# Attention stage of a streaming encoder: identity products for masks, index weights, order of the selection, split of the values

**Profile.** The page is one execution under the profiler, slowest core; times in us unless marked ns, Lnnn a source line. Parts: engine busy times, 40 slices in busy tenths (PEclk is TensorE's granted clock), DMA queues, the critical chain, the costliest instruction groups (busy, mean ns, idle before and its releaser), DMA issues. The chain is left out here.

```text
span 1447.7 us, 25014 instructions
## 1 busy us (share of the span) xinstructions
PE 1296.1 (90%) x11138; PEld 1234.4 (85%) x11138; DVE 834.1 (58%) x891; ACT 508.6 (35%) x536; POOL 53.8 (4%) x43
## 2 busy tenths in 40 slices
PE   4799999999789999977997587899999975999998
PEld 2699999977689999977885586799999965999998
DVE  4766633667636664349566684666763337667333
ACT  2443332532335333232453322343343223333322
POOL 0100000100001000000002200000000001000000
PEclk9899999998799999998998687899999988999998
DMA  5254454613015445452421000045454431454530
GB/s 188 65 172 154 166 175 154 187 62 98 30 59 174 151 169 174 151 178 80 137 97 37 7 9 6 9 153 166 156 173 168 155 117 54 153 162 158 174 117 33
DMA packets 98912, 174.67 MB, mean 121 GB/s; under 512 B 11700, under 2 KB 19020, under 8 KB 98822
## 3 DMA queue, kind: packets, MB, share of 16 engines
q1 hardware_dynamic: 98500, 173.22, 36.4%
q10 hardware_dynamic: 322, 0.10, 0.0%
HBM read 170.98 MB, written 2.33 MB: 120 GB/s over the span
## 5 line engine op out<-in xcount | busy, mean ns | idle before, releaser
L302 DVE TENSOR_TENSOR w_lo<-raw,w_hi 128x2048 fp32r<-128x2048 f32 (+1 forms) x104 | 237.9, 2288 | 314.7 <-ACT w_hi L288 314.4
L317 PE MATMUL PS<-mlp_x_hi,w_hi 128*128 128x288 f32 x1024 | 306.3, 299 | 12.3 <-DVE mlp_x_lo L390 7.1
L288 ACT ACTIVATE w_hi<-raw 128x2048 fp32r<-128x2048 f32 (+1 forms) x104 | 197.6, 1900 | 334.0 <-PE PS L319 332.1
L318 PE MATMUL PS<-mlp_x_hi,w_lo 128*128 128x288 f32 x1024 | 303.5, 296 | 0.0
L317 PE MATMUL PS<-ff_hi,w_hi 128*128 128x288 f32 x1024 | 303.1, 296 | 0.0
L319 PE MATMUL PS<-mlp_x_lo,w_hi 128*128 128x288 f32 x1024 | 302.5, 295 | 0.0
L318 PE MATMUL PS<-ff_hi,w_lo 128*128 128x288 f32 x1024 | 302.1, 295 | 0.0
L319 PE MATMUL PS<-ff_lo,w_hi 128*128 128x288 f32 x1024 | 301.1, 294 | 0.0
L317 PEld LDWEIGHTS PS<-mlp_x_hi,w_hi 128*128 128x128 f32 x1024 | 193.2, 189 | 15.2 <-issue 11.3
L319 PEld LDWEIGHTS PS<-mlp_x_lo,w_hi 128*128 128x128 f32 x1024 | 194.2, 190 | 0.0
L318 PEld LDWEIGHTS PS<-mlp_x_hi,w_lo 128*128 128x128 f32 x1024 | 193.6, 189 | 0.2
(11 more groups left out here) (440 smaller groups left out, 1478.6 us busy)
## 6 DMA issues: line engine op xcount, KB each, us to landing
raw<-in_w_up SPq DMA_DIRECT2D x64, 1024.0 KB, 5.3
raw<-in_w_down SPq DMA_DIRECT2D x64, 1024.0 KB, 5.0
raw<-in_attn_w_in SPq DMA_DIRECT2D x6, 1024.0 KB, 6.6
raw<-in_attn_w_out SPq DMA_DIRECT2D x4, 1024.0 KB, 5.1
raw<-in_rwkv_w_r SPq DMA_DIRECT2D x4, 1024.0 KB, 5.0
raw<-in_rwkv_w_k SPq DMA_DIRECT2D x4, 1024.0 KB, 6.3
raw<-in_rwkv_w_v SPq DMA_DIRECT2D x4, 1024.0 KB, 5.1
raw<-in_rwkv_w_o SPq DMA_DIRECT2D x4, 1024.0 KB, 5.0
```

The lines of the kernel that those rows point to most:

```text
L288: nc.scalar.activation(w_hi[:, n % SPLITS, :, 0:width], raw[:, n % RAWS, :, 0:width], ACT.Copy) \
L302: nc.vector.tensor_tensor(w_lo[:, n % SPLITS, :, 0:width], raw[:, n % RAWS, :, 0:width], w_hi[:, n % SPLITS, :, 0:width].bitcast(F32), ALU ...
L317: nc.tensor.matmul(out, hi, rhs_hi(k), start=first and k == 0, stop=False)
L318: nc.tensor.matmul(out, lo, rhs_hi(k), start=False, stop=False)
```

**Starting point.**

- median of three runs: 1455.05 us
- profiled execution: its own time, its span: 1449.8 us, 1447.7 us
- busy over the span: TensorE matmul, VectorE, ScalarE: 90%, 58%, 35%
- mean granted TensorE clock (share of 2.4 GHz): 0.935
- 278 to 300 us: TensorE busy, VectorE busy, clock: 22.00 us, 13.98 us, 0.84
- 300 to 322 us: 19.85, 15.64, 1.00
- 322 to 345 us: 22.21, 22.24, 1.00
- 345 to 360 us: 14.62, 7.36, 0.66
- 360 to 380 us: 12.77, 12.82, 0.72
- 380 to 393 us: 11.89, 9.14, 0.91
- 393 to 404 us: 7.19, 3.67, 0.84
- 288-column fp32r product of a split weight: 299 ns, 1,024 of them in one group

**Reference program.**

```python
def dsa_project(h, w_in, pos):            # h = rms_norm(x, ln1_g)
    p = h @ w_in                          # 1024 x 1864: q, k, v, qi, ki, wi
    ...
    wi = p[..., OFF_WI:]                  # 8 index weights a token
def dsa_attend(q, qi, wi, q_pos, keys_k, keys_v, keys_i, k_pos, topk):
    admissible = (k_pos[None, :] // CHUNK) <= (q_pos[:, None] // CHUNK)
    dots = jnp.einsum('bqhd,bld->bhql', qi, keys_i) * IDX_DIM ** -0.5
    score = jnp.einsum('bhql,bqh->bql', jax.nn.relu(dots), wi * IDX_HEADS ** -0.5)
    score = jnp.where(admissible[None], score, NEG_INF)
    top_score, idx = lax.top_k(score, topk)      # 64 of 256 (prompt), 136 of 544 (sample)
    valid = top_score > 0.5 * NEG_INF
    ...
    logits = jnp.einsum('bqhd,bqkd->bhqk', q, k_sel) * ATTN_HEAD_DIM ** -0.5
    logits = jnp.where(valid[:, None], logits, NEG_INF)
    probs = jax.nn.softmax(logits, axis=-1)
    return jnp.einsum('bhqk,bqkd->bqhd', probs, v_sel)      # then o @ w_out
```

**Modification.** The prompt masks are added by one fp32r product of 512 columns a bank, with an fp32r identity and the mask repeated by a broadcast, and the sample's mask by fp32r products too; ScalarE makes fp32r copies of identity, `rep4` and the fixed half of the first tile's mask. The index weights are made channel-wise (8 rows x 288 tokens), scaled by the shared `rstd` and turned to token rows; the sums of squares and the root for each token are gone. On VectorE three selection rounds (not two) lie between the two prompt maxima, none between the second maximum and the first normalisation, and `make_lo` of chunk `w_out + 1` comes after the second normalisation. TensorE issues the sample's logits ahead of the second tile's value products. Values have banks of their own in PSUM and are split from there into `x_hi` and `x_lo` in six parts; the tile `o` and the split behind it are gone.

```diff
-        TURN_TAIL = (2, 6)
+        VALUE_BANK = (2, 3, 4, 5, 6, 7)
+        VALUE_PARTS = tuple((g0, t) for t in (TILE1, TILE0, slice(SEQ, T)) for g0 in (0, 4))
...
-            pe.wait_ge(gained.sem, gained.at(3))
+            pe.wait_ge(gained.sem, gained.at(1))
             pe.wait_ge(S["var_ready"].sem, S["var_ready"].at(1))
-            sq3 = (squares[:, 0, TILE0], squares[:, 0, TILE1], sq_rep[:, :, :].rearrange("p a b -> p (a b)"))
-            for t in range(3):
-                nc.tensor.matmul(PS[:, 7, TOK_AT + 8 * t:TOK_AT + 8 * t + 8], sq3[t], ones[:, 0:8], start=True, stop=True)
-                for c in range(C):
-                    lhs = xg[:, c, t * P:(t + 1) * P] if t < 2 else xg_rep[:, c, :, :].rearrange("p a b -> p (a b)")
-                    mm = nc.tensor.matmul(PS[:, 7, WI_AT + 8 * t:WI_AT + 8 * t + 8], lhs, w_wi[:, c, :], start=c == 0,
-                                          stop=c == C - 1)
+            for c in range(C):
+                mm = nc.tensor.matmul(PS[0:IHEADS, 7, 0:T], w_wi[:, c, :], xg[:, c, :], start=c == 0, stop=c == C - 1)
             mm.then_inc(wi_pe.sem, 1)
             pe.wait_ge(evicted.sem, evicted.at(5))
             nc.tensor.matmul(PS[0:32, 0, 0:T], swaps[0:32, 0, 0:32], k_sin[:, :], start=True, stop=True)
             for i in range(2):
                 mm = nc.tensor.matmul(PS[:, 2 + i, 0:T], swaps[:, 1, :], ix_sin[:, i, :], start=True, stop=True)
             mm.then_inc(swapped.sem, 1)
+            pe.wait_ge(wi_scaled.sem, wi_scaled.at(1))
+            for t, (t0, n) in enumerate(TOK_TILES[0:2]):
+                nc.tensor.transpose(PS[:, 7, WI_AT + 8 * t:WI_AT + 8 * t + 8], wi_row[:, t0:t0 + n],
+                                    ident[0:IHEADS, 0:IHEADS])
+            for g in range(4):
+                mm = nc.tensor.matmul(PS[DEC * g:DEC * g + DEC, 7, WI_AT + 16:WI_AT + 24], wi_row[:, SEQ:T],
+                                      ident[0:IHEADS, 0:IHEADS], start=True, stop=True)
+            mm.then_inc(wi_pe.sem, 1)
             chunk(3, 4, CW - 3 * DI + DI)
...
             def prompt_masks(mask, bank, banks, L):
                 for b in range(bank, bank + banks):
-                    for col in range(0, 512, L):
-                        mm = nc.tensor.matmul(PS[:, b, col:col + L], ident, mask, start=False, stop=col + L == 512)
+                    mm = nc.tensor.matmul(PS[:, b, :].rearrange("p (g k) -> p g k", k=L), ident_r[:, :],
+                                          mask.unsqueeze(1).to_broadcast([P, 512 // L, L]), start=False, stop=True)
                 mm.then_inc(logits.sem, 1)
...
+            pe.wait_ge(fixed_r.sem, fixed_r.at(3))
...
-            prompt_masks(score1[:, :], 4, 4, SEQ)
+            prompt_masks(mask1[:, :], 4, 4, SEQ)
             prompt_logits(range(8), TILE0, 0, P)
...
-            pe.wait_ge(turned_out.sem, turned_out.at(1))
-            values(prob_t[1], 0, 4, 2, 2, own)
-            pe.wait_ge(turned_out.sem, turned_out.at(2))
-            values(prob_t[1], 4, 8, 2, 3, own)
             pe.wait_ge(exp_ready.sem, exp_ready.at(2))
             for g, b in enumerate(LOGIT_BANK_S):
                 lhs = q_s[:, 4 * g:4 * g + 4, :].rearrange("p a b -> p (a b)")
                 nc.tensor.matmul(PS[:, b, 0:HALF_S], lhs, keys_s[:, 0:HALF_S], start=True, stop=False)
                 nc.tensor.matmul(PS[:, b + 1, 0:PAST - HALF_S], lhs, keys_s[:, HALF_S:PAST], start=True, stop=False)
                 nc.tensor.matmul(PS[:, b + 1, PAST - HALF_S:HALF_S], lhs, k_rot[:, SEQ:T], start=False, stop=False)
+            for h in range(2):
+                pe.wait_ge(turned_out.sem, turned_out.at(h + 1))
+                values(prob_t[1], 4 * h, 4 * h + 4, 2, VALUE_BANK[h], own)
             pe.wait_ge(prob_ready.sem, prob_ready.at(2))
             turn(prob[0], 0, 8, 1, 4).then_inc(turned.sem, 1)
             pe.wait_ge(turned_out.sem, turned_out.at(3))
             for h in range(2):
-                pe.wait_ge(value_out.sem, value_out.at(h + 1))
-                values(prob_t[0], 4 * h, 4 * h + 4, 1, 2 + h, own)
+                values(prob_t[0], 4 * h, 4 * h + 4, 1, VALUE_BANK[2 + h], own)
             pe.wait_ge(masked.sem, masked.at(3))
             for g, b in enumerate(LOGIT_BANK_S):
                 for i in range(2):
-                    mm = nc.tensor.matmul(PS[:, b + i, 0:HALF_S], rep4[0:DEC, :], score_b[0:DEC, i * HALF_S:(i + 1) * HALF_S],
+                    mm = nc.tensor.matmul(PS[:, b + i, 0:HALF_S], rep4_r[:, :], mask_s[:, i * HALF_S:(i + 1) * HALF_S],
                                           start=False, stop=True)
                 mm.then_inc(logits.sem, 1)
-            pe.wait_ge(value_out.sem, value_out.at(3))
             for g in range(2):
+                pe.wait_ge(value_lo.sem, value_lo.at(g + 1))
                 pe.wait_ge(prob_ready.sem, prob_ready.at(3 + g))
-                nc.tensor.transpose(PS[0:DEC, TURN_TAIL[g], 0:P], prob[2][:, g, PAST:LS], ident)
-                turn(prob[2], g, g + 1, 4, 4 + g).then_inc(turned.sem, 1)
-            pe.wait_ge(value_out.sem, value_out.at(4))
+                nc.tensor.transpose(PS[0:DEC, 6 + g, 0:P], prob[2][:, g, PAST:LS], ident)
+                turn(prob[2], g, g + 1, 4, 2 + g).then_inc(turned.sem, 1)
             for g in range(2):
                 pe.wait_ge(turned_out.sem, turned_out.at(4 + g))
                 for k in range(5):
                     w, val = (DEC, v_tok[0:DEC, 2, :]) if k == 4 else (P, vc[:, k, :])
-                    mm = nc.tensor.matmul(PS[:, 3, g * P:(g + 1) * P], val, prob_t[2][0:w, g, k, :], start=k == 0,
+                    mm = nc.tensor.matmul(PS[:, VALUE_BANK[4 + g], 0:P], val, prob_t[2][0:w, g, k, :], start=k == 0,
                                           stop=k == 4)
-            mm.then_inc(value_ready.sem, 1)
+                mm.then_inc(value_ready.sem, 1)
...
-            act.wait_ge(gained.sem, gained.at(1))
-            Aa(xg_rep[:, :, :, :], xg[:, :, SEQ:T].unsqueeze(2).to_broadcast([P, C, 4, DEC]), ACT.Copy) \
-                .then_inc(gained.sem, 1)
-            act.wait_ge(S["added"].sem, S["added"].at(1))
-            Aa(sq_rep[:, :, :], squares[:, 0, SEQ:T].unsqueeze(1).to_broadcast([P, 4, DEC]), ACT.Copy) \
-                .then_inc(gained.sem, 1)
             act.wait_ge(S["var_ready"].sem, S["var_ready"].at(1))
             Aa(rstd[:, :], var[:, :], ACT.Sqrt).then_inc(S["rstd_ready"].sem, 1)
             make_hi(act, a + 3, repeat=DI)
-            act.wait_ge(tok_var.sem, tok_var.at(1))
-            Aa(tok[:, :, :], tok[:, :, :], ACT.Sqrt).then_inc(tok_root.sem, 1)
             make_hi(act, a + 4)
...
+            Aa(ident_r[:, :], ident, ACT.Copy).then_inc(fixed_r.sem, 1)
+            Aa(rep4_r[:, :], rep4[0:DEC, :], ACT.Copy).then_inc(fixed_r.sem, 1)
+            act.wait_ge(pool_s.sem, pool_s.at(3))
+            Aa(mask0[0:CHUNK, :], chunk_mask[:, :], ACT.Copy).then_inc(fixed_r.sem, 1)
             act.wait_ge(evicted.sem, evicted.at(11))
             Aa(q_s[:, :, :], qk[:, 0:HEADS, SEQ:T], ACT.Copy).then_inc(q_copied.sem, 1)
             make_hi(act, w_out + 1, early=True)
...
-            def value_copy(n, g0, t, bank):
-                act.wait_ge(value_ready.sem, value_ready.at(n))
-                Aa(o[:, g0:g0 + 4, t], PS[:, bank, :].rearrange("p (g n) -> p g n", n=P), ACT.Copy) \
-                    .then_inc(value_out.sem, 1)
+            def value_split(n):
+                g0, t = VALUE_PARTS[n]
+                act.wait_ge(value_ready.sem, value_ready.at(n + 1))
+                w = t.stop - t.start
+                Aa(x_hi[:, g0:g0 + 4, t], PS[:, VALUE_BANK[n], 0:4 * w].rearrange("p (g n) -> p g n", n=w), ACT.Copy) \
+                    .then_inc(value_hi.sem, 1)
 
             turn_out(1, prob_t[1][:, 0:4, :, :], 2, 2).then_inc(turned_out.sem, 1)
             turn_out(2, prob_t[1][:, 4:8, :, :], 4, 2).then_inc(turned_out.sem, 1)
-            value_copy(1, 0, TILE1, 2)
-            value_copy(2, 4, TILE1, 3)
+            value_split(0)
+            value_split(1)
             turn_out(3, prob_t[0][:, :, :, :], 4, 2).then_inc(turned_out.sem, 1)
-            value_copy(3, 0, TILE0, 2)
-            value_copy(4, 4, TILE0, 3)
+            value_split(2)
+            value_split(3)
             for g, b in enumerate(LOGIT_BANK_S):
                 act.wait_ge(max_ready.sem, max_ready.at(3 + g))
...
-                Aa(prob_t[2][0:DEC, g, 4, :], PS[0:DEC, TURN_TAIL[g], 0:P], ACT.Copy)
-                Aa(prob_t[2][:, g, 0:4, :], PS[:, 4 + g, :].rearrange("p (k n) -> p k n", n=P), ACT.Copy) \
+                Aa(prob_t[2][0:DEC, g, 4, :], PS[0:DEC, 6 + g, 0:P], ACT.Copy)
+                Aa(prob_t[2][:, g, 0:4, :], PS[:, 2 + g, :].rearrange("p (k n) -> p k n", n=P), ACT.Copy) \
                     .then_inc(turned_out.sem, 1)
-            act.wait_ge(value_ready.sem, value_ready.at(5))
-            Aa(o[:, :, SEQ:T], PS[:, 3, 0:2 * P].rearrange("p (h n) -> p h n", n=DEC), ACT.Copy) \
```

(83 more changed lines are left out.)

**Outcome.** New time over old: 0.9878, so faster.

The kernel after takes 1436.67 us, the median of four runs (1433.17 to 1437.91), beside 1453.53 us for the kernel before in its four: a ratio of 0.9878, 95% interval 0.9852 to 0.9904. The forecast was 1443 us, range 1437 to 1449. The profiled execution took 1435.61 us.

What follows compares the result with a forecast made beforehand. It took the attention stage to be bound by hand-overs between TensorE, VectorE and ScalarE, no engine full, the prompt's masked logits setting the order. Masks and order 8.5, split 2, index weights 1.5: 12 us off, 1443 us, range 1437 to 1449.

Steps and rivals of the forecast that it cites:

- The index weights: Index weights ahead of attention: eight 288-column products, 4.5 us plus turns, replace 3.9 + 3.1 us plus sums; 1.5 us less.
- The masks: Prompt's masked logits: 512-column single-pass products cut the first mask from 5.2 to 2.1 us, second 3.8 to 1.1; 5.8 less.
- way to slower: Granted clock stays at 1.2 GHz throughout; TensorE's 32 us from 360 to 404 become 52: 20 given back, 1463 us; slower 0.02.
- The order of the rounds: VectorE in attention: two selection rounds move behind the first normalisation and fill VectorE's waits; about 3 us earlier.
- The split: End of attention: copy and 1,152-column hi and lo shrink to 128-column pieces, 2.7 us less, minus 0.7 for one lo piece: 2.

**Why the gain was larger than predicted.**

The main cause of the measured gain is that the chain of the attention stage became 15.1 us shorter (166.9 to 151.8 us between the residual additions that enclose it, and 151.5 in a second trace of the kernel after), in three parts: 4.55 us up to the prompt's logits, 6.3 from there to the first normalisation, 4.3 from there to the end of the first half of the output projection. The prediction had 1.5, 8.5 and 2, 12 in all. Each part shortened the chain at the place that was forecast. The sizes were wrong, because the sum priced the products as if the granted clock of the products around them stayed as it was; the two terms that were too small outweigh the one that was too large, by 3.1 us.

- **The index weights (1.5 predicted, 4.55 measured) are the step that failed most.** The prediction compared the durations of the old and the new products and left out what the old ones did to the clock. In the trace before, the 24 products with 8 columns run from 285.6 us on, TensorE is busy without a gap, and yet from 290 us the granted clock is at 1.2 GHz (0.53 in the mean from 290 to 295 us); the third group takes 3.08 us where the first two took 1.93 each, and the swap products and the start of the next projection chunk run at that level too, 1.0 and about 0.8 us longer than after. With products of 288 columns the clock stays at 2.4 GHz. The old form alone put back cost 6.0 us and brought the fall back (0.50); the new products doubled to 7.93 us, longer than the old ones, cost 3.75 us and left the clock at 1.00. The working was also short of its own terms: 7.0 us of old products less 4.5 of new ones are 2.5, and the turns that had to be taken off took 0.4, so 2.1 and not 1.5, even without the sums of squares; the new products then took 4.0 us, not 4.5. A sign of the clock stood in the rows that the prediction used: the two groups of the old products have means of 256 and 330 ns for one and the same form. The Trainium skill, TensorE: Matmul & The Clock Gate, "What's actually happening", says that a throttled clock is the default and that activity releases it; the two levels agree with this trace (0.50 and 1.00), and in this trace the clock fell while the records stood back to back, 5.00 of 5.00 us busy at 0.53.
- **The masks (5.8 predicted, 2.1 measured).** The mask products themselves gave 5.7 us, as forecast: from their start to what follows them 5.01 and 3.88 us before, 1.88 and 1.33 after. That was in part luck. The price came from the 299 ns that a 288-column product lasts at 2.4 GHz while it overlaps its neighbours; behind the first of them the four new products started 0.42 us apart, with the clock at 1.2 GHz. At 2.4 GHz it would be about 0.24 us, an estimate from the 0.133 us between the starts of 288-column products. What was missing is what follows the masks. During the fp32 identity products the clock came back to 2.4 GHz, and the first tile's logits took 7.8 us; behind the short ones the clock stays at 1.2 GHz, from 345 to about 372 us, and the same logits take 11.4 us, 3.6 given back. With the old masks alone put back the mask products took 6.3 us more, the logits 7.4 us, and the stage was only 2.8 us longer. The prediction named a slow clock as its way to slower, but as something that would happen everywhere, and not as the price of this term.
- **The second tile's logits, ahead of the masks (nothing predicted, 1.1 measured).** They took 14.2 us before and 13.1 after, with the fall of the clock within them about 1 us later behind their start. The same products took 13.1 to 15.6 us in eight traces, so this is no proven effect of the change.
- **The order of the rounds (3 predicted, 3.1 measured).** Right: from second maximum to first normalisation 4.69 us before, 1.57 after, and 4.69 with the old order alone put back.
- **The split (2 predicted, 4.3 measured).** Ahead of the projection the term was nearly right, 2.8 us from the prompt's first normalisation on: 3.0 between the sample's normalisation and the projection (9.6 us before, 6.6 after), less 0.45 from the sample's first maximum to that normalisation, where VectorE now makes one piece of the split, and 0.25 ahead of both. Left out were 1.5 us in the projection's first half itself: 18.78 us before, with a clock at 1.2 GHz from 406.4 to 409.8 us, soon behind TensorE's idle 3.15 us, and 17.31 after, at 2.4 GHz and with no wait. With the copy and the late split alone put back the stage took 9.0 us more, of which 6.6 lie behind the first normalisation: 2.8 for copy and split, 2.1 in the projection, which began at a clock of 0.50, and 1.8 in the sample's value products, at 1.2 GHz too.
- **What was not put back alone.** The sample's mask products (2.10 us before, 0.77 after) and the earlier place of the sample's logits have no run of their own. From the first normalisation to the sample's first maximum it was 16.7 us before and 16.5 after, so together they gave little ahead of that maximum.
- **The rest of the program.** Its 1019 to 1027 us, the same code in eight traces, differ by up to 8 us, and by 3.9 between two executions of the kernel after. The forecast was counted from 1455.05 us, while the kernel before took 1453.53 in the runs beside the kernel after. 15.1 us off that are 1438.4, inside the range of 1437 to 1449 us, and the two medians of the kernel after, 1436.67 and 1437.59 us, lie 1 to 2 us below, which is within that spread and is put down to no step.
- **The way to slower** (1.2 GHz over all of the work behind 360 us, 20 us given back) came to 4 us in the logits of the first tile; from 372 to 384 us the clock was at 2.4 GHz (1.00).

**What to carry to other kernels.**

Before a small product is priced, read the granted clock of its own stretch and of the one behind it, and compare the mean durations of one form in one list: two groups of the same form at 256 and 330 ns say that the clock changed between them. The 8-column products here cost more than their own time, because the work behind them ran at 1.2 GHz for another 1.8 us of loss; and making a group of products shorter cost 4 us of the 6.3 back, because in the longer group the clock had come back. A price taken from products that overlap at 2.4 GHz can come true at 1.2 GHz by chance, so check the starts of two neighbours. In a stage of hand-overs, give each part its own mark in both traces, and don't look for 3 us in totals whose other parts spread by 8.

**What the runs showed of the hardware.**

- The granted clock fell to 1.2 GHz while TensorE had records without a gap: busy 5.00 of 5.00 us, clock 0.53, during fp32 products that load 128 x 128 activations and move 8 columns. With the operands exchanged, 8 columns loaded and 288 moved (16 records in 4.05 us, or 32 in 7.93), it stayed at 2.4 GHz.
- In the logits of 256 and 128 columns with every second product on 32 partitions it fell too, with the records again close together: ahead of 348.70 us before, and of 344.88 after. In both kernels with fp32 identity products for the masks it was back at 2.4 GHz by the end of the first mask, and fell again in the logits that follow.
- An fp32 product of 288 columns with 8 columns loaded took 4.05 / 8 = 0.51 us at 2.4 GHz, an fp32r one 0.133 us from start to start (the twelve that start from 283.75 to 285.21 us before: 1.46 / 11). An fp32 product stands in the trace as two records, 8 products as 16. The Trainium skill, FP8 and Floating Point Precision, "TensorE Precision Notes", says that true fp32 takes four passes through the array; the ratio of 3.8 agrees.
- The instant at which the clock falls in the logits differed by about 2 us between kernels with the same code up to there (first maximum 15.3 to 15.7 us behind the start of the logits in four traces, 17.7 in two). What decides it stays open.
